# Two edits to a four-mixer kernel: the second block's sums of squares between the first tile's products, and four raw weight buffers in the output stage

## The chip, the cores and the metric

One core of a Trainium2 chip runs the whole program in one launch. The metric is the device time of the execution in microseconds (us). TensorE is PE in the views, VectorE is DVE, ScalarE is ACT, GpSimd is POOL, and SyncE (SP) issues most of the DMAs.

## The reference, cut to what matters

The input is x with 2048 tokens of width 1024. Two blocks are applied, all in float32. The first is an RWKV-7 mixer, the second a gated convolution beside dilated window attention. Cut to the two places that the change touches:

```python
h = x * rsqrt(mean(x * x, axis=-1) + 1e-6) * norm            # first block, start
x_r, x_w, x_k, x_v, x_a, x_g = (h + (shift(h) - h) * mu[i] for i in range(6))
r = x_r @ w_in[:, 0:1024]                                     # and k, v, g, w_lo, a_lo
...
mix = softmax(stack(lses), axis=0)                            # second block, end
o = einsum('gbsh,gbshd->bshd', mix, stack(outs))
y = concat([y_conv, o * silu(z_attn)], axis=-1)
x = x + y @ w_out                                             # 2048 x 1024 by 1024 x 1024
```

## The kernel before, in words

The kernel keeps everything transposed, features on the 128 partitions and tokens along the free dimension, and runs stage after stage. Float32 products are made of three faster ones: each operand is split into a high part (a copy into the rounded type F32R) and a low part (the operand minus its high part), and `product_parts` (L116) gives high by high, high by low and low by high. Every weight tile therefore goes through three hands: a DMA brings it raw, ACT copies it into `w_hi`, and DVE subtracts to make `w_lo`; only then is the raw buffer free for the next DMA. Each engine runs its own program in order, and semaphores tie them together.

**First stage (`projection_programs`, L145).** The tokens are four blocks of 512, the features eight groups k of 128. For blocks 0 and 1, ACT squares each group (L357) into one of two buffers `sq`, and PE adds them over the features by a product with a matrix of ones into `var[b]` (L344); ACT may overwrite a buffer of `sq` once the sum two before it is done (`s_summed`). From `var[b]` ACT makes the inverse root (Ln at L364, Exp at L366) and DVE scales the block (L263). Blocks 2 and 3 are squared later, by POOL. The loop over the eight groups of block 0 runs on four engines: POOL takes the difference to the token before (L221), DVE blends (L269), ACT makes the high part (L350) and then squares the next group of block 1 (L357), and DVE makes the low part (L275), which lets the products with that group go (`s_x_lo`). On PE, all sixteen sums of blocks 0 and 1 stand ahead of the first product. After that come 128 output tiles of 24 products each (L331), (q, r) in the code, into two PSUM buffers `ps`; ACT copies a tile out (L394). After the loop ACT takes the inverse root of block 1 and then `weights(0, 2)` and `weights(0, 3)` (L370); DVE takes `weights(0, 2)` (L280), eight scalings of block 1, `weights(0, 3)`, and only then the first blend of the next quarter. In ACT's program the high part of that blend stands ahead of the copy of the first tile, and the third tile needs that copy.

There is one raw buffer `w` here; the DMA of weights j waits for `w_lo` of j - 1 (L207, L208).

**Last stage (`attention_and_output`, L2586).** The window attention ends, and the output product begins. Block b is 512 tokens, j one of eight output groups of 128 columns. Rows k of the first half (`FIRST`) come from the convolution, those of the second (`REST`) from the attention. For the latter DVE weights the three partial results (`weighted`, L2765), POOL adds them (L2714, L2716), PE turns them (`turn`, L2881), DVE gates (L2776), ACT makes the high part (L2939) and DVE the low part (L2780). The eight weight tiles are loaded in two raw buffers by turns, `w[j % 2]` (L2639): the load of j waits for `w_lo[j - 2]` (L2638). DVE's order for block 0 is written out by hand (L2821 to L2840): `weighted(0,0)`, `weights(1)`, `weighted(0,1)`, `weights(2)`, then gates, weightings and `weights(3)` to `weights(5)` by turns, and at the end `weights(6)`, `weights(7)`, then `small(2)`, the shares of block 1, which wait for `part(2)`. PE's order for block 0 is six `FIRST` halves, each waiting for its `w_lo[j]`, with turns between, then the wait for all of `y_lo`, six `REST` halves, with `turn(1, 0)` after the fifth and `turn(1, 1)` after the sixth, then tiles 6 and 7.

SP's order after the attention is: the load of `z`, weights 3, the convolution's block 1, weights 4 to 7, the wait that all attention results are stored (`outputs_stored`), three loads of the residual `res` (L2660), the partial results `part(2)` and `part(3)` (L2655). Then, for each tile, its store and the load of the residual three tiles on.

Of the kernel before, what the change touches and what calls it, by code (L numbers as in the profile page):

```python
# [16 lines left out]
KT = D // 128  # L17
# [127 lines left out]
def projection_programs(sems, buffers, src, h, gain, vec, w_in, proj):  # L145
# [172 lines left out]
    def tensor(pe):  # L318
        def body(q, r, last):
            i, j, e = r % 2, r % KT, r // KT % 2  # L320
            if j == 0 and (q or r):
                pe.wait_ge(s_x_lo, q * PER + (r + KT + 2))
            if r < KT:
                pe.wait_ge(s_w_lo, q * KT + (j + 2))
            pe.wait_ge(s_ps_free, q * PER + (r + 1))
            for k in range(KT):
                if q == 0 and r == 0:
                    pe.wait_ge(s_x_lo, k + 3)
                parts = product_parts(w_hi[:, j, k, :], w_lo[:, j, k, :], x_hi[e][:, k, :], x_lo[e][:, k, :])
                for m, (wp, xp) in enumerate(parts):  # L330
                    mm = pe.matmul(ps[i][:], wp, xp, start=k == 0 and m == 0,  # L331
                                   stop=k == KT - 1 and m == len(parts) - 1)
            mm.then_inc(s_mm, 1)
            if q == 0 and r in (KT - 1, 2 * KT - 1):
                b = 2 + r // KT
                pe.wait_ge(s_part, (2 * KT - 1) * (b - 1))
                pe.matmul(var[b][:], ones[:], sq[1][:], start=True, stop=True).then_inc(s_total, 1)

        pe.wait_ge(s_ones, 2)
        for b in range(2):  # L340
            for k in range(KT):
                n = b * KT + k
                pe.wait_ge(s_square, n + 1)
                pe.matmul(var[b][:], ones[:], sq[n % 2][:], start=k == 0, stop=k == KT - 1).then_inc(s_summed, 1)  # L344
        blocks(pe, body)

    def scalar(act, beside):
# [2238 lines left out]
def attention_and_output(nc, window, buffers, partial, z_gate, y_conv, w_out, residual, dst, ident):  # L2586

    NG, NB, BANKS, RING = len(DILATIONS), T // 512, 6, 3
    with ExitStack() as c:
# [7 lines left out]
        def sem(n):  # L2597
            return sems.new(f"mo_{n}")
# [3 lines left out]
        prod = [sb(f"prod{i}", [128, NG, HEADS, DH]) for i in range(2)]  # L2602
        z = sb("z", [128, CB, 512])
        y2 = [sb(f"y2{i}", [128, CB, 128]) for i in range(2)]
        res, out = ([sb(f"{n}{i}", [128, 512]) for i in range(RING)] for n in ("res", "out"))
        part = [sb(f"part{i}", [128, 2, NG, HEADS, DH + 2]) for i in range(2)]
        w_hi, w_lo = ([sb(f"{n}0", [128, KT, 128], F32R)] + rest for n, rest in zip(("w_hi", "w_lo"), later))
        y_hi, y_lo = ([sb(f"{n}0", [128, KT, 512], F32R), rest] for n, rest in zip(("y_hi", "y_lo"), y1))
        conv = sb("conv", [128, CB, 512])
        w = [sb(f"w{i}", [128, KT, 128]) for i in range(2)]  # L2610
        top, tot, inv = (sb(n, [128, 2, HEADS]) for n in ("top", "tot", "inv"))
        e = [sb(f"e{i}", [128, 2, NG, HEADS]) for i in range(2)]
        ed = sb("ed", [128, 2, NG, HEADS])
        ps = [c.enter_context(nc.psum_tensor(f"mo_ps{i}", [128, 512], F32)) for i in range(BANKS)]
        turned = [c.enter_context(nc.psum_tensor(f"mo_turned{i}", [128, CB, 128], F32)) for i in range(2)]
        s_w, s_res, s_out = ([sem(f"{n}{i}") for i in range(k)] for n, k in (("w", 2), ("res", RING), ("out", RING)))
        s_part = [sem(f"part{i}") for i in range(2)]
        (s_w_hi, s_w_lo, s_conv, s_z, s_conv_hi, s_conv_lo, s_exp, s_low, s_small, s_weight, s_prod, s_add, s_turned,
         s_gated, s_hi, s_lo, s_mm, s_sum) = (sem(n) for n in (
# [14 lines left out]
        @block.sync  # L2634
        def _(sp):
            def load_w(j):
                if j >= 2:
                    sp.wait_ge(s_w_lo, j - 1)  # L2638
                sp.dma_start(w[j % 2][:], w_cols[:, :, quarter(j)]).then_inc(s_w[j % 2], 16)  # L2639

            def load_conv(b):
                if b:
                    sp.wait_ge(s_conv_lo, CB * b)
                sp.dma_start(conv[:], conv_v[:, :, cols(b)]).then_inc(s_conv, 16)

            def load_z(b):
                if b:
                    sp.wait_ge(s_gated, 4 * b)
                sp.dma_start(z[:], z_v[:, :, cols(b)]).then_inc(s_z, 16)

            def load_part(p):
                if p >= 2:
                    sp.wait_ge(s_prod, 2 * (p - 1))
                for i in range(2):
                    sp.dma_start(part[p % 2][:, i].rearrange("p g h e -> p g (h e)"),  # L2655
                                 part_v[:, 2 * p + i]).then_inc(s_part[p % 2], 16)

            def load_res(n):
                if n < NB * KT:
                    sp.dma_start(res[n % RING][:], res_v[:, n % KT, cols(n // KT)]).then_inc(s_res[n % RING], 16)  # L2660

            def beside(t):
                if t == NS - 8:
                    load_w(0)
                    load_conv(0)
                    load_w(1)
                if t == NS - 6:
                    dilated_read(sp)
                    outputs_stored(sp, NS - 8)
                    load_part(0)  # L2670
                    load_part(1)
                if t == NS - 4:
                    load_w(2)

            window_sync(sp, beside)
            window_read(sp)
            load_z(0)
            for j in range(3, KT):
                load_w(j)
                if j == 3:  # L2680
                    load_conv(1)
            outputs_stored(sp, NS)
            for n in range(RING):
                load_res(n)
            load_part(2)
            load_part(3)
            for b in range(NB):
                for j in range(KT):
                    n = b * KT + j
                    if j == 0 and b + 1 < NB:  # L2690
                        load_z(b + 1)
                    sp.wait_ge(s_sum, n + 1)
                    sp.dma_start(dst_v[:, j, cols(b)], out[n % RING][:]).then_inc(s_out[n % RING], 16)
                    load_res(n + RING)
                    if j == 2 and b + 2 < NB:
                        load_conv(b + 2)
                    if j == 3 and b + 2 < NB:
                        load_part(2 * b + 4)
                    if j == 6 and b + 2 < NB:
                        load_part(2 * b + 5)  # L2700
            for i in range(RING):
                sp.wait_ge(s_out[i], 16 * len(range(i, NB * KT, RING)))
# [16 lines left out]
        def _(dve):  # L2719
            def weights(j):  # L2720
                dve.wait_ge(s_w_hi, j + 1)
                dve.tensor_tensor(w_lo[j][:], w[j % 2][:], w_hi[j][:], ALU.subtract).then_inc(s_w_lo, 1)  # L2722

            def conv_low(b, k):
                dve.wait_ge(s_conv_hi, CB * b + k + 1)
# [57 lines left out]
            def total(b, j):  # L2783
                n = b * KT + j
                dve.wait_ge(s_mm, n + 1)
                dve.wait_ge(s_res[n % RING], 16 * (n // RING + 1))
                if n >= RING:
                    dve.wait_ge(s_out[n % RING], 16 * (n // RING))
                dve.tensor_tensor(out[n % RING][:], ps[n % BANKS][:], res[n % RING][:], ALU.add).then_inc(s_sum, 1)

            def piece(b, j):
                if j == 0:
# [126 lines left out]
        @block.scalar  # L2919
        def _(act):  # L2920
            def weights(j):
                act.wait_ge(s_w[j % 2], 16 * (j // 2 + 1))
                act.copy(w_hi[j][:], w[j % 2][:]).then_inc(s_w_hi, 1)

            def conv_high(b, k):
                if b >= 2:
                    act.wait_ge(s_mm, KT * (b - 1))
                act.wait_ge(s_conv, 16 * (b + 1))
                act.copy(y_hi[b % 2][:, k, :], conv[:, k, :]).then_inc(s_conv_hi, 1)

            def exponent(p):
                act.wait_ge(s_low, p + 1)
                if p >= 2:
                    act.wait_ge(s_prod, 2 * (p - 1))
                act.activation(e[p % 2][:], ed[:], ACT.Exp).then_inc(s_exp, 1)

            def high(b, i):
                act.wait_ge(s_gated, 4 * b + i + 1)
                act.copy(y_hi[b % 2][:, CB:KT, quarter(i)], y2[i % 2][:]).then_inc(s_hi, 1)  # L2939

            def beside(t):
                if t == NS - 7:
                    weights(0)
                if NS - 6 <= t < NS - 2:
                    conv_high(0, t - NS + 6)
                if t == NS - 4:
                    exponent(0)
                if t == NS - 2:
                    exponent(1)

            window_scalar(act, beside)
            for j in (1, 2, 3):
                weights(j)
            high(0, 0)
            weights(4)
            high(0, 1)
            weights(5)
            for i in (2, 3):
                high(0, i)
            weights(6)  # L2960
            weights(7)
            for b in range(1, NB):
                exponent(2 * b)
                for k in range(CB):
                    conv_high(b, k)
                exponent(2 * b + 1)
                for i in range(4):
                    high(b, i)
# [89 lines left out]
```

## Time and profile before

| what | value |
|---|---|
| times of three runs | 3108.91, 3105.56, 3090.75 us |
| median | 3105.56 us |
| the profiled execution's own time | 3103.45 us |
| its span | 3101.6 us |
| PE busy | 2881.4 us (93%) |
| DVE, ACT, POOL busy | 1603.5, 1082.7, 619.5 us |
| mean granted clock of TensorE | 0.975 |

The span is what the trace covers; the profiled execution's own time is 1.85 us more. A share of busy time is an average over stages with different limits, so each edit has to be read in the stretch where it acts: the first 110 us and the last 210 us.

### The profile page before, as it was taken

What the parts mean: (1) busy time and instruction counts of PE and PEld (TensorE: products, weight loads), DVE (VectorE), ACT (ScalarE), POOL (GpSimd) and SP (SyncE); (2) the same over time, 40 slices, a digit from 0 to 9 for tenths busy, and PEclk for the clock granted to TensorE, in tenths of its full rate; (3) what the DMA queues carried; (4) which work ended last, traced back from release to release, by engine and by line L of the source; (5) the groups of instructions that cost most, each with busy time, mean ns of one, the idle gap of its engine ahead of it and who ended that gap; (6) DMA issues with size and microseconds to landing.
All of it is one profiled execution on the core that took longest, in us unless ns stands there. A gap on an engine that the chain in (4) does not pass through costs nothing. (4 is left out here: it accounts for less than half of the span.)

```text
span 3101.6 us, 77931 instructions
## 1 busy us (share of the span) xinstructions
PE 2881.4 (93%) x34698; PEld 2361.3 (76%) x34698; DVE 1603.5 (52%) x2628; ACT 1082.7 (35%) x2003; POOL 619.5 (20%) x417
## 2 busy tenths in 40 slices
PE   7999999999878888888888999999999999999899
PEld 4887888887467777777787778888877887777677
DVE  5533232432267777777763663222377304777762
ACT  4223332322645445454453441001122113556310
POOL 5522222210023232232321120000000001332320
PEclk9999999999989999999998999999999999999999
DMA  5123331211653232332306763111111226225472
GB/s 174 62 78 116 104 107 48 95 48 57 214 152 98 79 105 74 96 97 78 108 18 191 225 181 83 34 41 41 40 63 62 89 90 232 71 90 180 155 247 85
DMA packets 342221, 326.15 MB, mean 105 GB/s; under 512 B 14159, under 2 KB 254159, under 8 KB 341248
## 3 DMA queue, kind: packets, MB, share of 16 engines
q1 hardware_dynamic: 313296, 261.72, 27.9%
q10 hardware_dynamic: 24480, 47.21, 4.3%
q0 software_dynamic: 4112, 12.25, 1.5%
q8 instruction: 274, 4.49, 0.6%
q14 instruction: 59, 0.48, 0.1%
HBM read 203.18 MB, written 122.64 MB: 105 GB/s over the span
## 5 line engine op out<-in xcount | busy, mean ns | idle before, releaser
L331 PE MATMUL pj_ps<-pj_x_hi,pj_w_hi 128*128 128x512 f32 x1024 | 402.7, 393 | 11.4 <-DVE pj_w_lo L280 6.7
L331 PE MATMUL pj_ps<-pj_x_hi,pj_w_lo 128*128 128x512 f32 x1024 | 400.0, 391 | 0.0
L331 PE MATMUL pj_ps<-pj_x_lo,pj_w_hi 128*128 128x512 f32 x1024 | 400.0, 391 | 0.0
L2017 PE MATMUL dm_ps<-h_hi,dm_w_hi 128*128 128x512 f32 x896 | 279.5, 393 | 0.0
L2017 PE MATMUL dm_ps<-h_hi,dm_w_lo 128*128 128x512 f32 x896 | 275.9, 389 | 0.0
L2017 PE MATMUL dm_ps<-h_lo,dm_w_hi 128*128 128x512 f32 x896 | 275.8, 389 | 0.0
L221 POOL TENSOR_TENSOR pj_x<-h 128x512 f32<-128x512 f32 x128 | 166.9, 1305 | 487.3 <-DVE pj_x_lo L275 438.8
L275 DVE TENSOR_TENSOR pj_x_lo<-pj_x,pj_x_hi 128x512 fp32r<-128x512 f32 x128 | 91.6, 715 | 321.5 <-ACT pj_x_hi L350 321.3
L331 PEld LDWEIGHTS pj_ps<-pj_x_hi,pj_w_hi 128*128 128x128 f32 x1024 | 193.2, 189 | 55.4 <-DVE pj_w_lo L280 9.3
L331 PEld LDWEIGHTS pj_ps<-pj_x_lo,pj_w_hi 128*128 128x128 f32 x1024 | 193.4, 189 | 41.3 <-issue 1.0
L331 PEld LDWEIGHTS pj_ps<-pj_x_hi,pj_w_lo 128*128 128x128 f32 x1024 | 193.2, 189 | 40.5
L2017 PEld LDWEIGHTS dm_ps<-h_hi,dm_w_hi 128*128 128x128 f32 x896 | 168.2, 188 | 38.6 <-issue 4.3
L2017 PEld LDWEIGHTS dm_ps<-h_hi,dm_w_lo 128*128 128x128 f32 x896 | 168.2, 188 | 35.0
L2017 PEld LDWEIGHTS dm_ps<-h_lo,dm_w_hi 128*128 128x128 f32 x896 | 168.2, 188 | 34.9
L2442 DVE CUSTOM_DVE_ANT_0 wa_sc<-wa_sps,wa_table 128x256 f32<-128x256 f32 (+2 forms) x360 | 115.5, 358 | 68.5 <-PE wa_sps L2499 68.5
L2563 ACT ACTIVATE wa_p<-wa_sc,wa_ob 128x256 f32<-128x256 f32 (+2 forms) x384 | 145.9, 453 | 2.8 <-DVE wa_ob L2442 2.6
L1108 DVE TENSOR_TENSOR rw_w<-rw_ps,rw_cst 128x512 f16<-128x512 f32 x160 | 106.8, 686 | 63.8 <-PE rw_ps L1304 62.2
L2531 PE MATMUL wa_ops<-wa_vt,wa_pt 128*64 128x65 f32 (+1 forms) x2560 | 134.4, 233 | 1.4 <-DVE wa_pt L2455 0.6
L965 ACT CAST rw_x<-rw_ps 128x512 f16<-128x512 f32 x160 | 95.5, 597 | 111.1 <-PE rw_ps L1319 109.4
L2531 PEld LDWEIGHTS wa_ops<-wa_vt,wa_pt 128*64 128x64 f32 (+1 forms) x2560 | 99.7, 136 | 42.5 <-issue 27.5
L1862 POOL MEMSET dm_out<- 128x16 f32 x4 | 0.5, 128 | 638.2 <-DMA z_gate<-dm_out 638.2
L350 ACT CAST pj_x_hi<-pj_x 128x512 fp32r<-128x512 f32 x128 | 79.4, 620 | 118.3 <-DVE pj_x L269 74.0
(268 smaller groups left out, 5893.4 us busy)
## 6 DMA issues: line engine op xcount, KB each, us to landing
proj<-pj_out ACTq DMA_DIRECT2D x128, 256.0 KB, 2.5
pj_w<-w_in SPq DMA_DIRECT2D x32, 512.0 KB, 4.3
proj<-lr_out SPq DMA_DIRECT2D x32, 512.0 KB, 5.8
dm_w<-w_out SPq DMA_DIRECT2D x32, 512.0 KB, 5.3
dm_w<-w_in SPq DMA_DIRECT2D x30, 512.0 KB, 4.9
partial<-wa_ob SPq DMA_DIRECT2D x48, 264.0 KB, 2.2
mo_part<-partial SPq DMA_DIRECT2D x16, 792.0 KB, 9.1
wa_vt<-v_rows SPq DMA_DIRECT2D x44, 260.0 KB, 3.2
```

What stands on the lines that cost most here:

```text
L221: pool.tensor_tensor(x[k % 2][:], h[:, k, t0:t0 + QT], h[:, k, t0 + 1:t0 + QT + 1], ALU.subtract).then_inc(s_diff, 1)
L275: dve.tensor_tensor(x_lo[i][:, k, :], x[k % 2][:], x_hi[i][:, k, :], ALU.subtract).then_inc(s_x_lo, 1)
L331: mm = pe.matmul(ps[i][:], wp, xp, start=k == 0 and m == 0, stop=k == KT - 1 and m == len(parts) - 1)
L350: act.copy(x_hi[quarter % 2][:, k, :], x[k % 2][:]).then_inc(s_x_hi, 1)
L965: act.copy(wide(x16, g), PS[:, XB[g], :])
L1108: f.did(dve.tensor_tensor(w16[:, g], bank(XB[g], CHUNK), merge_mask(l), ALU.mult), "w_sb")
L1862: pool.memset(out[i][hv][:, :, :, DH:DH + 1], 1.0).then_inc(s_one, 1)
L2017: last = pe.matmul(PS[:, 2 * i + b, :], wp, hp[:, k, t0:t0 + 512], start=k == 0 and m == 0, stop=k == KT - 1 and m == len(parts) - 1)
L2442: last = dve.tensor_tensor_reduce(sc[u % 2][:, jj, m, 0:w], S_PS[u % 2][m][:, jj, 0:w], (first[0] if t < EARLY else table[g])[:, h, col:co ...
L2531: last = pe.matmul(O_PS[hf][Q, col:col + DH + 1], pt[pair % 2][0:rows, m, k, Q], vt[i % NV][0:rows, (DH + 1) * h:(DH + 1) * (h + 1)], star ...
L2563: last = act.activation(p[u % 2][:, jj, m, 0:w], sc[u % 2][:, jj, m, 0:w], ACT.Exp, bias=ob[t % NO][:, h, DH + 1:DH + 2], scale=-1.0)
```

## The change

First edit: PE issues only block 0's eight sums ahead of the tiles. The sum of block 1's group k is issued in the first tile, right behind that tile's products with group k. The tile's own signal is given before the last sum.

Second edit: `res` and `out`, six buffers of 128x512, become one tensor `both`; four of the six, in two pairs, are two more raw weight buffers. The eight weights use the buffers 0, 1, 0, 2, 3, 1, 0, 2. So the loads of weights 3 and 4 wait for no `w_lo`, those of 5, 6 and 7 for `w_lo[1]`, `w_lo[2]` and `w_lo[3]`. On SP `outputs_stored` moves ahead of these loads, the convolution's block 1 comes after weights 5 and no longer after weights 3, and ahead of the first residual a wait for all eight `w_lo` is added, since a residual lands where raw weights were. The first addition on DVE has the same wait.

```diff
@@ first stage, tensor(pe)
                     mm = pe.matmul(ps[i][:], wp, xp, start=k == 0 and m == 0,
                                    stop=k == KT - 1 and m == len(parts) - 1)
-            mm.then_inc(s_mm, 1)
+                if q == 0 and r == 0:
+                    if k == KT - 1:
+                        mm.then_inc(s_mm, 1)
+                    square_sum(1, k)
+            if q or r:
+                mm.then_inc(s_mm, 1)
...
+        def square_sum(b, k):
+            n = b * KT + k
+            pe.wait_ge(s_square, n + 1)
+            pe.matmul(var[b][:], ones[:], sq[n % 2][:], start=k == 0, stop=k == KT - 1).then_inc(s_summed, 1)
+
         pe.wait_ge(s_ones, 2)
-        for b in range(2):
-            for k in range(KT):
-                n = b * KT + k
-                pe.wait_ge(s_square, n + 1)
-                pe.matmul(var[b][:], ones[:], sq[n % 2][:], start=k == 0, stop=k == KT - 1).then_inc(s_summed, 1)
+        for k in range(KT):
+            square_sum(0, k)
@@ last stage
-        res, out = ([sb(f"{n}{i}", [128, 512]) for i in range(RING)] for n in ("res", "out"))
+        both = sb("res_out", [128, 2 * RING, 512])
+        res, out = ([both[:, RING * m + i] for i in range(RING)] for m in range(2))
...
+        raw = [w[0][:], w[1][:]]
+        raw += [both[:, i:i + 2].rearrange("p i (k c) -> p (i k) c", c=128) for i in (2, 4)]
+        RAW_OF = (0, 1, 0, 2, 3, 1, 0, 2)
...
             def load_w(j):
-                if j >= 2:
-                    sp.wait_ge(s_w_lo, j - 1)
-                sp.dma_start(w[j % 2][:], w_cols[:, :, quarter(j)]).then_inc(s_w[j % 2], 16)
+                before = [i for i in range(j) if RAW_OF[i] == RAW_OF[j]]
+                if before:
+                    sp.wait_ge(s_w_lo, before[-1] + 1)
+                sp.dma_start(raw[RAW_OF[j]], w_cols[:, :, quarter(j)]).then_inc(s_w[RAW_OF[j]], 16)
...
             load_z(0)
+            outputs_stored(sp, NS)
             for j in range(3, KT):
                 load_w(j)
-                if j == 3:
+                if j == 5:
                     load_conv(1)
-            outputs_stored(sp, NS)
+            sp.wait_ge(s_w_lo, KT)
             for n in range(RING):
                 load_res(n)
             load_part(2)
...
                 dve.wait_ge(s_res[n % RING], 16 * (n // RING + 1))
+                if n == 0:
+                    dve.wait_ge(s_w_lo, KT)
...
             def weights(j):
-                act.wait_ge(s_w[j % 2], 16 * (j // 2 + 1))
-                act.copy(w_hi[j][:], w[j % 2][:]).then_inc(s_w_hi, 1)
+                act.wait_ge(s_w[RAW_OF[j]], 16 * RAW_OF[:j + 1].count(RAW_OF[j]))
+                act.copy(w_hi[j][:], raw[RAW_OF[j]]).then_inc(s_w_hi, 1)
```

The remaining lines only rename (`raw[RAW_OF[j]]` for `w[j % 2][:]`, `res[...]` for `res[...][:]`).

## Rows read from the trace of the kernel before

**Rows 1.** The page's first part: busy time of each engine, share of the span, instructions.
```profile
PE 2881.4 (93%) x34698; PEld 2361.3 (76%) x34698; DVE 1603.5 (52%) x2628; ACT 1082.7 (35%) x2003; POOL 619.5 (20%) x417
```

**Rows 2.** Timeline, first stage, ACT: start, duration, what [idle before <-releaser].
```profile
27.29 0.62 ACT L350 CAST pj_x_hi<-pj_x 128x512 fp32r<-128x512 f32 x1 [0.96 <-DVE pj_x L269]
...
40.76 0.66 ACT L364 ACTIVATE pj_var<-pj_var,pj_eps 128x512 f32<-128x512 f32 x1 [0.45 <-PE pj_var L344]
...
44.22 1.05 ACT L370 CAST pj_w_hi<-pj_w 128x1024 fp32r<-128x1024 f32 x1 [2.19 <-DMA pj_w<-w_in]
```

**Rows 3.** Timeline, first stage, DVE.
```profile
23.80 0.69 DVE L275 TENSOR_TENSOR pj_x_lo<-pj_x,pj_x_hi 128x512 fp32r<-128x512 f32 x1
...
40.34 0.69 DVE L275 TENSOR_TENSOR pj_x_lo<-pj_x,pj_x_hi 128x512 fp32r<-128x512 f32 x1 [0.68 <-ACT pj_x_hi L350]
45.31 1.23 DVE L280 TENSOR_TENSOR pj_w_lo<-pj_w,pj_w_hi 128x1024 fp32r<-128x1024 f32 x1 [4.28 <-ACT pj_w_hi L370]
46.45 5.35 DVE L263 SCALAR_TENSOR_TENSOR h<-h,vec,pj_var 128x512 f32<-128x512 f32 x8
51.71 2.05 DVE L280 TENSOR_TENSOR pj_w_lo<-pj_w,pj_w_hi 128x1024 fp32r<-128x1024 f32 x1
```

**Rows 4.** Timeline, first stage, PE: sums of squares (L344), products (L331).
```profile
24.35 2.07 PE L344 MATMUL pj_var<-pj_out,pj_ones 128*128 128x512 f32 x2 [3.00 <-ACT pj_out L357]
...
34.82 1.12 PE L344 MATMUL pj_var<-pj_scaled,pj_ones 128*128 128x512 f32 x2 [0.98 <-ACT pj_scaled L357]
...
39.73 1.41 PE L331 MATMUL pj_ps<-pj_x_hi,pj_w_hi 128*128 128x512 f32 x1
...
55.70 0.47 PE L331 MATMUL pj_ps<-pj_x_hi,pj_w_hi 128*128 128x512 f32 x1 [3.20 <-ACT pj_out L394]
```

**Rows 5.** Waits, 2890 to 2985 us: us in total, times, longest.
```profile
ACT mo_w_hi L2923 <- DMA mo_w<-w_out: 9.8, 3, 5.9
...
PE mo_ps L2870 <- DVE mo_w_lo L2722: 5.3, 4, 2.6
...
DVE mo_top L2733 <- DMA mo_part<-partial: 3.6, 1, 3.6
...
DVE mo_w_lo L2722 <- ACT mo_w_hi L2923: 0.3, 1, 0.3
```

**Rows 6.** Timeline, last stage, DVE.
```profile
2909.53 2.25 DVE L2765 TENSOR_TENSOR mo_prod<-mo_part,mo_e 128x1536 f32<-128x1536 f32 x1
2911.70 1.21 DVE L2722 TENSOR_TENSOR mo_w_lo<-mo_w,mo_w_hi 128x1024 fp32r<-128x1024 f32 x1
...
2925.75 2.36 DVE L2722 TENSOR_TENSOR mo_w_lo<-mo_w,mo_w_hi 128x1024 fp32r<-128x1024 f32 x2 [0.26 <-ACT mo_w_hi L2923]
2931.75 0.19 DVE L2733 TENSOR_TENSOR mo_top<-mo_part 128x16 f32<-128x16 f32 x1 [3.64 <-DMA mo_part<-partial]
```

**Rows 7.** Timeline, last stage, SP's DMA issues.
```profile
2897.39 0.38 SPq L2639 DMA_DIRECT2D mo_w<-w_out  x1
...
2920.49 1.34 SPq L2660 DMA_DIRECT2D mo_res<-x2T  x3
```

**Rows 8.** DMA issues, 2895 to 2912 us: KB each, us to landing.
```profile
partial<-wa_ob SPq DMA_DIRECT2D x1, 264.0 KB, 3.1
```

**Rows 9.** The chain that ended last, from 2500 us on: start, duration, what.
```profile
2922.36 9.36 DMA mo_part<-partial
...
2952.11 9.62 DMA mo_res<-x2T
...
2964.53 19.36 PE mo_ps L2870 x84
```

**Rows 10.** Timeline, last stage, PE: the turns of block 1.
```profile
2940.88 0.60 PE L2881 MATMUL mo_turned<-basic,mo_prod 128*128 128x128 f32 x4
...
2953.47 0.66 PE L2881 MATMUL mo_turned<-basic,mo_prod 128*128 128x128 f32 x4 [2.61 <-POOL mo_prod L2716]
```

**Rows 11.** Windows: us, busy of PE, PEld, DVE, ACT, POOL, granted clock, DMA share, GB/s.
```profile
2950.00:2960.00 10.00, 7.39 (x28) 5.67 (x27) 6.75 (x9) 1.25 (x2) 5.86 (x4) 0.83 0.98 366
```

More of the change, by code:

```diff
@@ L2615, in attention_and_output @@
         turned = [c.enter_context(nc.psum_tensor(f"mo_turned{i}", [128, CB, 128], F32)) for i in range(2)]
-        s_w, s_res, s_out = ([sem(f"{n}{i}") for i in range(k)] for n, k in (("w", 2), ("res", RING), ("out", RING)))
+        s_w, s_res, s_out = ([sem(f"{n}{i}") for i in range(k)] for n, k in (("w", 4), ("res", RING), ("out", RING)))
         s_part = [sem(f"part{i}") for i in range(2)]
@@ L2659, in load_res @@
                 if n < NB * KT:
-                    sp.dma_start(res[n % RING][:], res_v[:, n % KT, cols(n // KT)]).then_inc(s_res[n % RING], 16)
+                    sp.dma_start(res[n % RING], res_v[:, n % KT, cols(n // KT)]).then_inc(s_res[n % RING], 16)
             def beside(t):
@@ L2692, in _ @@
                     sp.wait_ge(s_sum, n + 1)
-                    sp.dma_start(dst_v[:, j, cols(b)], out[n % RING][:]).then_inc(s_out[n % RING], 16)
+                    sp.dma_start(dst_v[:, j, cols(b)], out[n % RING]).then_inc(s_out[n % RING], 16)
                     load_res(n + RING)
@@ L2721, in weights @@
                 dve.wait_ge(s_w_hi, j + 1)
-                dve.tensor_tensor(w_lo[j][:], w[j % 2][:], w_hi[j][:], ALU.subtract).then_inc(s_w_lo, 1)
+                dve.tensor_tensor(w_lo[j][:], raw[RAW_OF[j]], w_hi[j][:], ALU.subtract).then_inc(s_w_lo, 1)
             def conv_low(b, k):
@@ L2786, in total @@
                 dve.wait_ge(s_res[n % RING], 16 * (n // RING + 1))
+                if n == 0:
+                    dve.wait_ge(s_w_lo, KT)
                 if n >= RING:
                     dve.wait_ge(s_out[n % RING], 16 * (n // RING))
-                dve.tensor_tensor(out[n % RING][:], ps[n % BANKS][:], res[n % RING][:], ALU.add).then_inc(s_sum, 1)
+                dve.tensor_tensor(out[n % RING], ps[n % BANKS][:], res[n % RING], ALU.add).then_inc(s_sum, 1)
             def piece(b, j):
```

## The prediction

> **What bounds the kernel now.** I read the page's busy times first: PE is busy 93% of the span, no other engine much over half [rows 1]. So a change pays where PE stands still or runs at the lower clock, and costs where it makes PE stand longer. Next come the timelines of the engines in the stretch of each edit, read for who releases PE. In the first stage the products start at 39.73 us, two tiles run, then PE stands 3.20 us until ACT has copied the first tile out; the third tile starts at 55.70 [rows 4]. The copy is late because of a chain on ACT and DVE: the cast of weights 2 waits for its DMA until 44.22 [rows 2], DVE takes these weights at 45.31, scales block 1 from 46.45, takes weights 3 at 51.71 [rows 3], and only then makes the blend whose high part stands ahead of the copy on ACT. From 55.70 on PE sets the pace. In the last stage I read the table of waits and then the chain. ACT waits 9.8 us for raw weights, PE 5.3 us for `w_lo`, but DVE only 0.3 us for the cast between the two [rows 5]. The chain runs through the landing of `part(2)` (9.36 us), later through a residual (9.62 us), to PE's second block at 2964.53, from where products follow each other every 19.36/84 = 0.23 us [rows 9].
>
> **First edit: sums between products.** Nothing is added or removed; eight sums move. A sum costs 1.12 us at the full clock and 2.07 us at the lower one [rows 4], three products 0.7 us and twice that, 1.4. The products that started at 39.73 now start group by group, the first when its low part is done at 23.80 + 0.69 = 24.49, the last at 40.34 + 0.69 = 41.03 [rows 3]. So the first tile ends at about 45 us; it used to end a tile (24 products, 5.5 us) ahead of 55.70 - 3.20, at 47. That gain of PE is lost at once, since the third tile waits for ACT's copy, which the chain above sets, and that chain starts with a DMA.
>
> What the move costs is in that chain. The last sum was done before ACT's Ln at 40.76 [rows 2]; now it stands behind the products with group 7, which wait for 41.03. Adding products and sum at either clock, Ln starts at 42.9 to 44.5. Besides, ACT itself is slowed in the loop: it may overwrite a buffer of `sq` only after the sum two before, and that sum now stands behind products that wait for a low part. The high part at 27.29 had 0.96 us of idle time ahead of it [rows 2], so the square in front of it ran from 25.71 to 26.33. That square needs the sum of group 0: 24.49 + 1.4 + 2.07, both at the lower clock of the row at 24.35, is 27.96, or 2.25 us late, and 1.3 us of it reaches the high part and with it DVE's low part. Once the clock is up, products and sum take 1.8 us in a loop of 0.98 + 1.12 = 2.1 us [rows 4], so no more is lost, but for the passage where ACT also casts weights 1 (1.05 us), some 0.7. The loop ends 1.3 to 2.0 us later and Ln starts at 44.2 to 46.5. Ln and Exp take 1.3 us. ACT is then free at 45.5 to 47.8, and the cast at 44.22, ahead of which ACT idled 2.19 us [rows 2], is 1.3 to 3.6 us late. `w_lo[2]`, the scalings, the DMA of weights 3, the copy and the third tile follow it. Bounds: at best 0, the loop doesn't slip and the clock is up; it can't be below, because the raw weights don't land earlier (their DMA waits for `w_lo[1]`, which the loop can only delay). At worst 3.6. I take **2.5 us**, the upper half, since PE pauses some 2 to 3 us ahead of group 6, where DVE makes `w_lo[1]`, and the row at 24.35 shows the lower clock behind a pause of 3.00. PE's idle time before the third tile grows from 3.2 to about 8 us; I count nothing more for it.
>
> **Second edit: four raw buffers.** The loads of weights 4 to 7 no longer wait for the weights before the last. What would that release? PE waits for `w_lo[2]` to `w_lo[5]`. But DVE has weights 4 in its program behind the weighting at 2909.53, which runs 2.25 us, and takes them the moment that is over, at 2911.70, with no idle time ahead [rows 6]; its whole wait for casts in this stretch is 0.3 us [rows 5]. ACT's 9.8 us of waiting is covered by DVE's queue. Gain: **0**; the far bound is the whole 5.3 us.
>
> The Trainium skill (Trainium Kernel Development and Optimization, Best Practices) advises double-buffering so that DMAs overlap compute. By it ACT's 9.8 us of waiting call for more buffers, and this edit would gain the 5.3 us; by DVE's 0.3 us the buffers were not what PE waited for, and it gains nothing.
>
> `outputs_stored` now stands ahead of weights 3. The last store, issued just before 2895, lands 3.1 us after its issue [rows 8], at 2898.0; weights 3 were issued at 2897.39 [rows 7]. The load is about 0.6 us late. DVE's queue covers that as it covers ACT's waits: cost 0, at most 0.6. The convolution's block 1 goes out about 1 us later; its low parts stand behind `small(2)`, after 2931.75.
>
> The new wait is the dear part. SP now issues the first residual when `w_lo[7]` is done. Weights 6 and 7 stand last in DVE's hand-written order and end at 2925.75 + 2.36 = 2928.11 [rows 6]; nothing above moves them. The first residual went out at 2920.49 [rows 7], so it and all behind it on SP's queue, `part(2)`, `part(3)` and `z`, leave 7.6 us later. Who waits: DVE idled 3.64 us for `part(2)` until 2931.75 [rows 6], so there is no slack. Behind `small(2)` on DVE stand the low parts of the convolution, the weighting of block 1 and the first additions; behind the weighting POOL's sums and PE's turns. One load of weights that was in flight ahead of the residuals is out of the way; its 512 KB at 366 GB/s [rows 11] are 1.4 us, of which 0 to all may be given back. So `part(2)` lands 6.2 to 7.6 us later; I take 7.0. PE turned block 1 at 2940.88 without waiting [rows 10] and gets there at the same time now: it stands about 7 us. It also stood 2.61 us at 2953.47, waiting for the same chain of DVE and POOL [rows 10], so the chain moves as a whole and PE's faster arrival takes nothing up. Cost **7.0 us**. Bounds: 3.6 if the 2.61 us are taken up after all, 9.3 if the clock's fall in the gap (1.7 us, rival C) comes on top.
>
> **Sum.** 2.5 + 7.0 = 9.5 us on top of the profiled execution's own 3103.45 (its span and 1.85 us around it): 3113.0. That execution is 2.1 us under the median of the three runs, 3105.56, and these spread over 18 us.
>
> **The rivals.** *A, the loads were the bound: faster.* Place: the `w_lo` that PE waits for in the first halves. If these come as soon as raw weights do, PE's 5.3 us go, `w_lo[7]` comes early enough that the residuals aren't held, and the time is 3103.45 - 5.3 = 3098. For it: ACT's 9.8 us. Against: DVE's queue without a gap. It decides if DVE, reaching weights 4 at 2911.70, would have found the cast not done. *B, the delays don't reach PE: no change.* If the sums keep up at the full clock (0) and the parts, with the queue before them empty, land so much faster that only 0 to 3 us are left: 3103 to 3106. Against: 9.36 us of landing with DVE idle at its end. *C, the clock makes it dearer.* In the window around PE's gap of 2.61 us the granted clock is 0.83 over 10 us [rows 11], that is 3.4 us at 1.2 GHz instead of 2.4, which loses 1.7 us. If the new gap of 7 us and the longer one before the third tile each add such a stretch that nothing covers: 9.5 + 3.4, or 3116.4. In the sum it counts nothing, because PE waits for the DVE chain afterwards anyway and a slower PE only shortens that wait, and the third tile starts behind a gap already.
>
> The Trainium skill (TensorE: Matmul & The Clock Gate, Why this matters for your kernels) asks for no idle gaps between bursts of products, since the clock falls in them. The window of rows 11 agrees; by that rule alone C would be the outcome, at 3116.4.
>
> **How the numbers follow.** The forecast has 0.60, A 0.12 (3098), B 0.14 (3103 to 3106), C 0.14 (3116 to 3118). The forecast's own range is the unknown costs, 0 to 3.6 plus 3.6 to 9.3, so 3107 to 3116. With A, B and C and a few us for the spread of runs on the upper side it is 3098 to 3122. About 1% (31 us) is what a measurement of this kernel can tell from no change. None of the cases comes near it on either side: faster 0.01, within 0.96, slower 0.03, for something that I don't see.
>
> **What would show it.** First stage: products between sums from 24.5 us on; Ln at 44 to 46.5; the cast of weights 2 held by ACT's own work and no longer by the DMA; the third tile at 57 to 59 us. If it starts at 55.7 or before, that step is wrong. Last stage: weights 4 and 5 issued within 1 us of weights 3, their casts earlier, yet `w_lo[4]` still right behind the same weighting at about 2911.7 plus the shift of the first stage; the first residual right behind the last `w_lo`; DVE idle about 10 us ahead of `small(2)`; the first turn of block 1 with a wait of about 7 us. If `w_lo[4]` comes 3 us sooner, A holds; if that first turn waits under 3 us, B. If the time moves while these two stretches don't, the whole working is wrong.

## The result and the profile after

The changed kernel takes 3110.89 us (median of 10 runs, 3103.68 to 3124.66), the one before 3102.09 us (10 runs, 3090.75 to 3115.3). The ratio is 1.0036, with a 95% interval of 1.002 to 1.0052: some 11 us slower by the ratio and 8.8 by the medians. The forecast was 3113.0 us. The profiled execution has a span of 3109.1 us, 7.5 more than before. The whole span is a blunt tool here, so each place is read against a mark of its own: in the last stage the start of DVE's first weighting, 2894.46 us before and 2892.66 after.

**First stage.** The timeline of the changed kernel, ACT, in the loop over the groups and behind it (start, duration, what, idle before and releaser):

```profile
28.29 0.63 ACT L364 ACTIVATE pj_scaled<-h 128x512 f32<-128x512 f32 x1 [2.25 <-PE pj_var L347]
...
45.02 0.66 ACT L371 ACTIVATE pj_var<-pj_var,pj_eps 128x512 f32<-128x512 f32 x1 [2.63 <-PE pj_var L347]
45.72 0.58 ACT L373 ACTIVATE pj_var<-pj_var 128x512 f32<-128x512 f32 x1
46.21 1.04 ACT L377 CAST pj_w_hi<-pj_w 128x1024 fp32r<-128x1024 f32 x1
```

The square of group 2 waits 2.25 us for a sum that stands behind products, Ln starts at 45.02 instead of 40.76, and the cast of weights 2 comes straight behind Exp, with no idle time, where it waited 2.19 us for its DMA before [rows 2]. PE in the same stage:

```profile
24.87 0.77 PE L331 MATMUL pj_ps<-pj_x_hi,pj_w_hi 128*128 128x512 f32 x1 [7.26 <-DVE pj_x_lo L275]
...
41.13 0.50 PE L331 MATMUL pj_ps<-pj_x_hi,pj_w_hi 128*128 128x512 f32 x1 [2.13 <-DVE pj_x_lo L275]
41.93 1.02 PE L347 MATMUL pj_var<-pj_scaled,pj_ones 128*128 128x512 f32 x2
...
57.64 0.76 PE L331 MATMUL pj_ps<-pj_x_hi,pj_w_hi 128*128 128x512 f32 x1 [7.18 <-ACT pj_out L401]
```

The products start 15 us sooner, and the third tile waits 7.18 us instead of 3.20 [rows 4] and starts 1.94 us later.

**Last stage.** The table of waits of the changed kernel, 2893 to 2990 us (in total, times, longest), answers to rows 5:

```profile
DVE mo_top L2746 <- DMA mo_part<-partial: 11.1, 1, 11.1
...
PE mo_turned L2896 <- POOL mo_prod L2729: 9.9, 4, 6.7
ACT mo_w_hi L2938 <- DMA mo_res_out<-w_out: 7.7, 2, 7.5
...
PE mo_ps L2885 <- DVE mo_w_lo L2735: 5.3, 4, 2.6
...
DVE mo_w_lo L2735 <- ACT mo_w_hi L2938: 0.5, 2, 0.3
```

ACT waits 2 us less for raw weights and PE exactly as long as before for `w_lo`, 5.3 us. DVE's wait for `part(2)` went from 3.6 to 11.1 us. SP and DVE, to be read beside rows 6 and 7:

```profile
2895.59 1.01 SPq L2651 DMA_DIRECT2D mo_res_out<-w_out  x2
...
2905.53 0.37 SPq L2651 DMA_DIRECT2D mo_res_out<-w_out  x1
2926.37 1.29 SPq L2672 DMA_DIRECT2D mo_res_out<-x2T  x3
```

```profile
2907.72 2.24 DVE L2778 TENSOR_TENSOR mo_prod<-mo_part,mo_e 128x1536 f32<-128x1536 f32 x1
2909.89 1.21 DVE L2735 TENSOR_TENSOR mo_w_lo<-mo_res_out,mo_w_hi 128x1024 fp32r<-128x1024 f32 x1
...
2925.13 1.22 DVE L2735 TENSOR_TENSOR mo_w_lo<-mo_res_out,mo_w_hi 128x1024 fp32r<-128x1024 f32 x1
2937.44 0.19 DVE L2746 TENSOR_TENSOR mo_top<-mo_part 128x16 f32<-128x16 f32 x1 [11.10 <-DMA mo_part<-partial]
```

The last raw weights are under way at 2905.53, and nothing on DVE moves: weights 4 come right behind the weighting, as in rows 6. SP then stands 20 us and issues the residuals at 2926.37, when `w_lo[7]` ends (2925.13 + 1.22). Counted from the first weighting, that is 33.7 us instead of 26.0. PE and the chain:

```profile
2945.97 1.12 PE L2896 MATMUL mo_turned<-basic,mo_prod 128*128 128x128 f32 x4 [6.67 <-POOL mo_prod L2729]
...
2959.11 0.66 PE L2896 MATMUL mo_turned<-basic,mo_prod 128*128 128x128 f32 x4 [1.38 <-POOL mo_prod L2729]
...
2970.40 0.50 PE L2885 MATMUL mo_ps<-mo_y_hi,mo_w_hi 128*128 128x512 f32 x1 [1.94 <-DVE mo_y_lo L2793]
```

```profile
2928.18 9.24 DMA mo_part<-partial
...
2957.61 9.99 DMA mo_res_out<-x2T
...
2970.40 20.96 PE mo_ps L2885 x84
```

The first turn of block 1, which waited for nothing in rows 10, waits 6.67 us; the second half of block 1's first tile starts 77.7 us behind the first weighting instead of 70.1 [rows 9], 7.7 later. Then 84 products take 20.96 us instead of 19.36, 1.6 us more. The windows of 10 us from their start, first the changed kernel, then the one before, show a stretch at the lower clock (1.2 GHz) in the changed one, by a granted clock of 0.83 against 1.00 (us, then busy time of PE, PEld, DVE, ACT, POOL, granted clock, DMA share, GB/s):

```profile
2970.40:2980.40 10.00, 10.00 (x37) 8.09 (x38) 9.48 (x15) 2.31 (x5) 2.91 (x2) 0.83 0.85 307
```
```profile
2964.53:2974.53 10.00, 10.00 (x44) 8.27 (x45) 9.48 (x15) 2.32 (x5) 2.91 (x2) 1.00 0.86 317
```

From the first weighting to the end of the span it takes 216.4 us, before 207.1: 9.3 us. With the 1.9 us of the first stage that is 11.2. The span grew by less because the part between third tile and first weighting took 2835.0 us here and 2838.8 before; in the executions below it lies anywhere from 2827 to 2856, whatever the kernel does at its ends.

### The profile page after: what moved, and what is told of

The parts are those of the page before. It is cut to its first block and busy times, and to the rows that moved or that the text cites. A ratio compares the mean times of both kernels' runs of the same rounds, so it can differ in the third digit from the quotient of the medians.

```text
span 3109.1 us, 77931 instructions
## 1 busy us (share of the span) xinstructions
PE 2886.8 (93%) x34698; PEld 2368.5 (76%) x34698; DVE 1601.7 (52%) x2628; ACT 1081.9 (35%) x2003; POOL 620.0 (20%) x417
## 5 line engine op out<-in xcount | busy, mean ns | idle before, releaser
L331 PE MATMUL pj_ps<-pj_x_hi,pj_w_hi 128*128 128x512 f32 x1024 | 404.6, 395 | 24.3 <-DVE pj_x_lo L275 12.7
L331 PE MATMUL pj_ps<-pj_x_lo,pj_w_hi 128*128 128x512 f32 x1024 | 400.7, 391 | 0.0
L331 PE MATMUL pj_ps<-pj_x_hi,pj_w_lo 128*128 128x512 f32 x1024 | 400.4, 391 | 0.0
L331 PEld LDWEIGHTS pj_ps<-pj_x_hi,pj_w_hi 128*128 128x128 f32 x1024 | 193.5, 189 | 74.0 <-issue 16.4
L331 PEld LDWEIGHTS pj_ps<-pj_x_lo,pj_w_hi 128*128 128x128 f32 x1024 | 193.7, 189 | 40.9 <-issue 1.2
L331 PEld LDWEIGHTS pj_ps<-pj_x_hi,pj_w_lo 128*128 128x128 f32 x1024 | 193.6, 189 | 40.5
```

The lines of the kernel that those rows point to most:

```text
L331: mm = pe.matmul(ps[i][:], wp, xp, start=k == 0 and m == 0, stop=k == KT - 1 and m == len(parts) - 1)
```

## The experiments

Each run gives a ratio to the kernel before on the same chip, and its profile the two marks: the start of the third tile, and the time from the first weighting to the end of the span ("last stage").

| run | ratio, 95% interval | third tile, us | last stage, us |
|---|---|---|---|
| before | 1 | 55.70 | 207.1 |
| changed | 1.0036 (1.002 to 1.0052) | 57.64 | 216.4 |
| e1_sums_only | 1.0007 (0.999 to 1.0023) | 57.98 | 207.4 |
| e2_buffers_only | 1.0027 (1.0006 to 1.0048) | 56.03 | 214.5 |
| e3_parts_first | 0.9986 (0.9965 to 1.0008) | 58.76 | 204.6 |
| e4_sum_ahead | 1.0021 (1.0002 to 1.004) | 56.08 | 216.0 |
| e11_wait_only | 1.0028 (1.0016 to 1.0041) | 56.71 | 216.5 |
| e5_copy_first | 1.0003 (0.9987 to 1.002) | 51.95 | 204.6 |
| e6_sums_copy_first | 1.0011 (0.9994 to 1.0029) | 53.89 | 207.5 |
| e7_parts_two_buffers | 0.9983 (0.9963 to 1.0003) | 55.93 | 203.2 |
| e8_order_two_buffers | 0.9988 (0.9973 to 1.0003) | 56.56 | 201.0 |
| e9_order_four_buffers | 0.9985 (0.9969 to 1.0001) | 55.66 | 197.7 |
| e10_order_and_copy | 0.9976 (0.9961 to 0.9992) | 53.12 | 197.9 |

The runs are described below. In e5, e6 and e10 ACT's copy of the first tile is moved, and the third tile with it. The ratios of e1, e3 and e5 to e9 can't be told from no change: what these runs show, they show in the marks, from one execution each.

The last mark has a spread of its own, and part of it is the clock's. In block 0 PE runs twelve products behind a wait of about 2.6 us for `w_lo[4]` and twelve behind one of 1.9 us for `w_lo[5]`. The windows of these two groups, first the kernel before, then the changed one (columns as above):

```profile
2912.97:2917.41 4.44, 4.44 (x13) 3.49 (x14) 1.62 (x1) 0.00 (x0) 2.68 (x2) 0.62 0.40 118
2919.92:2922.79 2.87, 2.87 (x12) 2.31 (x13) 0.54 (x1) 0.00 (x0) 0.00 (x0) 1.00 0.56 169
```
```profile
2911.16:2914.06 2.90, 2.90 (x13) 2.31 (x14) 1.64 (x1) 0.00 (x0) 2.70 (x2) 1.00 0.01 4
2916.57:2921.03 4.46, 4.46 (x13) 3.45 (x14) 0.55 (x1) 0.00 (x0) 0.00 (x0) 0.62 0.00 0
```

A group takes 2.9 us at a granted clock of 1.00 and 4.5 us at 0.62. By the spacing of their products, the first group is the slow one in the kernel before, e1 and e6, the second in the changed kernel, e2, e5, e7 and e11, both in e3 and e4, neither in e8 to e10, where DVE has another order. A slow first group makes the turn behind it, DVE's gate and `w_lo[5]` some 1.6 us later, and with two raw buffers the last load of weights, and all behind it on SP, waits for `w_lo[5]`. So e5, whose last stage is that of the kernel before, issues the residuals 24.5 us behind the first weighting and not 26.0, has `part(2)` 2.3 us sooner and takes 204.6 us, where e1 and e6 take 207.4 and 207.5. The four runs with the wait in front of the partial results take 214.5 to 216.5 us, clear of all these.

**e1_sums_only** is the kernel before with the first edit alone.

> Only the first edit. Theory: third tile starts 1.9 us later than before (55.7 to 57.6), tile 4 and later some 3 us later because of a longer stretch at the lower clock, of which PE's waits for w_lo later in the stage take up about 2; last stage as before, 207 us from the first weighting to the end of the span. Time +0.5 to +3 us, not told from no change. Rival (the first edit alone makes the whole +11): +8 or more, and the last stage as before.

Third tile of this run:

```profile
57.98 0.77 PE L331 MATMUL pj_ps<-pj_x_hi,pj_w_hi 128*128 128x512 f32 x1 [7.20 <-ACT pj_out L401]
```

The mark moves by 2.3 us, the last stage stays, and the time can't be told from no change. The rival, 8 us or more, falls: the interval ends at 7. The tiles after that are later by a little more: ACT copies the fourth at 71.98, in the changed kernel at 71.59, before at 68.51.

**e2_buffers_only** is the kernel before with the second edit alone.

> Only the second edit. Theory: the first stage as before (third tile at 55.7), the first residual issued right after the last w_lo, DVE idle 11 us for part(2), first turn of block 1 waits 6 to 7 us, 216 us from the first weighting to the end of the span instead of 207; time +7.5 to +10 us. Rival (earlier raw weights help and the first edit is to blame): 203 us or less, time -4 us.

Its DVE and PE:

```profile
2937.41 0.19 DVE L2739 TENSOR_TENSOR mo_top<-mo_part 128x16 f32<-128x16 f32 x1 [11.33 <-DMA mo_part<-partial]
```
```profile
2945.94 1.12 PE L2889 MATMUL mo_turned<-basic,mo_prod 128*128 128x128 f32 x4 [6.96 <-POOL mo_prod L2722]
...
2969.82 0.50 PE L2878 MATMUL mo_ps<-mo_y_hi,mo_w_hi 128*128 128x512 f32 x1 [1.38 <-DVE mo_y_lo L2786]
```

The first stage is as before and the last has the whole delay of 7.4 us. So the second edit makes most of the result. The slow stretch in the 84 products is missing here: they take 19.38 us. Against e5, where the same group of block 0 is slow, the delay is 9.9 us.

**e11_wait_only** asks whether it is the four loads, the shared memory or the bare wait.

```diff
             outputs_stored(sp, NS)
+            sp.wait_ge(s_w_lo, KT)
             for n in range(RING):
                 load_res(n)
```

> The kernel before with nothing added but the wait for all eight w_lo ahead of the first residual on SP; two raw buffers. Theory (the wait alone makes the cost of the second edit): the first residual some 8 us later, DVE idle 10 to 11.5 us for part(2), the first turn of block 1 waits 6 to 7 us, 214 to 217 us from the first weighting to the end of the span; time +6 to +10 us. Rival (four loads at once or the shared memory of raw weights and residuals cost): under 210 us.

```profile
2928.51 0.19 DVE L2734 TENSOR_TENSOR mo_top<-mo_part 128x16 f32<-128x16 f32 x1 [11.06 <-DMA mo_part<-partial]
```

With two raw buffers and everything else as before, the one wait gives 216.5 us and a ratio of 1.0028. That is the second edit's cost; loads and memory add nothing that shows.

**e3_parts_first** keeps the changed kernel and takes the partial results out from behind the wait.

```diff
+            load_part(2)
+            load_part(3)
             sp.wait_ge(s_w_lo, KT)
             for n in range(RING):
                 load_res(n)
-            load_part(2)
-            load_part(3)
```

> The changed kernel with the loads of part(2) and part(3) ahead of SP's new wait; the residuals still behind it. Theory (what costs is the partial results behind the wait, not the residuals): DVE's idle time ahead of small(2) falls from 11 us to under 1, the first turn of block 1 waits for nothing, the last stage falls from 216 to 203 to 207 us; time 9 to 13 us under the changed kernel, so at or just under the one before. Rival (the residuals are what is late): the last stage stays above 213 us.

```profile
2910.17 4.97 SPq L2667 DMA_DIRECT2D mo_part<-partial  x4
2932.15 1.28 SPq L2672 DMA_DIRECT2D mo_res_out<-x2T  x3
```
```profile
2932.04 0.18 DVE L2746 TENSOR_TENSOR mo_top<-mo_part 128x16 f32<-128x16 f32 x1
```
```profile
2944.92 0.60 PE L2896 MATMUL mo_turned<-basic,mo_prod 128*128 128x128 f32 x4
```

The residuals still go out behind `w_lo[7]`, but DVE no longer waits for `part(2)` at all and PE turns without a wait (no bracket in their rows), and the last stage takes 204.6 us: 11.8 under the changed kernel. It is also 2.5 under the one before, where DVE idled 3.64 us [rows 6], but e5 has 204.6 without this order, so a gain on the kernel before isn't shown by this run. What was late were the partial results, not the residuals.

**e7_parts_two_buffers** does the same without the second edit: `load_part(2)` behind weights 5, `load_part(3)` behind weights 6.

```diff
+                if j == 5:
+                    load_part(2)
+                if j == 6:
+                    load_part(3)
...
-            load_part(2)
-            load_part(3)
```

> The kernel before, two raw buffers and DVE's order as they were, with part(2) and part(3) loaded between the last weights. Theory (the order of SP's queue is what counts, not the buffers): DVE's wait for part(2) goes from 3.6 us to under 1, and from the first weighting to the end of the span it takes 203 to 206 us, as in the run with the changed kernel's buffers and the partial results first (204.6). Rival (the buffers helped there): 207 us or more.

203.2 us, as forecast: the gain of e3 on the changed kernel is one of SP's order, and the buffers had no part in it. Against e5, where the same group of block 0 is slow, it is 1.4 us.

**e4_sum_ahead** takes up the first edit: each sum ahead of the products with its group.

```diff
                 if q == 0 and r == 0:
+                    square_sum(1, k)
                     pe.wait_ge(s_x_lo, k + 3)
...
-                    square_sum(1, k)
```

> The changed kernel with each sum of block 1 ahead of the first tile's products with its group instead of behind them. Theory (the sums' place behind the low part delays Ln): the square of group 2 of block 1 waits under 0.3 us instead of 2.25, Ln starts at 41 to 42 instead of 45.0, the cast of weights 2 waits for its DMA again, the third tile starts at 55.5 to 56. Time 0 to 3 us under the changed kernel. Rival (the products in between slow the loop by PE's occupation or the memory): Ln stays at 44 or later.

Its ACT:

```profile
42.40 0.66 ACT L371 ACTIVATE pj_var<-pj_var,pj_eps 128x512 f32<-128x512 f32 x1 [1.68 <-PE pj_var L347]
43.09 0.58 ACT L373 ACTIVATE pj_var<-pj_var 128x512 f32<-128x512 f32 x1
44.64 1.05 ACT L377 CAST pj_w_hi<-pj_w 128x1024 fp32r<-128x1024 f32 x1 [0.96 <-DMA pj_w<-w_in]
```

Ln starts 2.6 us sooner than in the changed kernel, a little later than forecast; the cast waits for its DMA again, and the third tile is at 56.08, where it stands without the edit (55.7 to 56.7 in six executions). The place of the sums behind the products is the cost. PE idles 7.00 us there all the same, for the copy: the early tiles win nothing.

**e5_copy_first** moves ACT's copy of the first tile ahead of the high part that waits for DVE's blend, in the kernel before, and **e6_sums_copy_first** does it with the first edit.

```diff
-            if at := next_input(q, r, last):
+            first_tile = q == 0 and r == 0
+            if not first_tile and (at := next_input(q, r, last)):
                 high(*at)
...
                 act.copy(out_sb[o][:], ps[i][:]).then_inc(s_ps_free, 1)
+            if first_tile:
+                high(*next_input(q, r, last))
```

> The kernel before, with ACT's copy of the first tile ahead of the high part of the next quarter's first blend. Theory (the third tile waits for that copy, and the copy for the chain of weights): the third tile starts at 52 to 53 us instead of 55.7 with no wait for the copy, later waits for w_lo take back a part; the first stage ends 0 to 3 us earlier. Rival (something else holds the third tile, w_lo[2] or the second PSUM buffer): it starts at 55 or later.

> The same copy ahead, with the first edit. Theory (the first edit's delay sits in the chain from Ln to the cast of weights 3, and the copy now stands right behind that cast): third tile at 54 to 55, still 1.5 to 2.5 us after that of the run without the first edit; the edit has no use here either. Rival (with the copy out of the way the earlier first tile pays): third tile at 51 or before.

PE of e5, from the third tile on:

```profile
51.95 0.47 PE L331 MATMUL pj_ps<-pj_x_hi,pj_w_hi 128*128 128x512 f32 x1
...
59.72 0.47 PE L331 MATMUL pj_ps<-pj_x_hi,pj_w_hi 128*128 128x512 f32 x1 [2.08 <-ACT pj_out L395]
77.13 0.50 PE L331 MATMUL pj_ps<-pj_x_hi,pj_w_hi 128*128 128x512 f32 x1 [0.81 <-DVE pj_w_lo L280]
84.62 0.50 PE L331 MATMUL pj_ps<-pj_x_hi,pj_w_hi 128*128 128x512 f32 x1 [1.75 <-DVE pj_w_lo L280]
```

The third tile starts at 51.95 with no wait. By the eighth 0.5 us is left: ACT copies it at 90.39 us, before at 90.91; the second tile's copy and then `w_lo` are late next. In e6 the third tile starts at 53.89, 1.9 us behind e5: the first edit is late by the same amount with the copy out of the way. Ratios 1.0003 (0.9987 to 1.002) and 1.0011 (0.9994 to 1.0029): no change.

**e8_order_two_buffers and e9_order_four_buffers** test the claim that DVE's order, and not the loads, made PE wait for `w_lo`. Both load the partial results early; e8 has two raw buffers (it is e7 with this order), e9 the second edit's four.

```diff
                 gate(0, i)
+                if i == 1:
+                    weights(4)
                 if i < 2:
                     weighted(0, i + 2)
-                if i < 3:
-                    weights(i + 3)
+                if i == 0:
+                    weights(3)
+                if i == 1:
+                    weights(5)
                 low(0, i)
```

> The kernel before with two raw buffers; part(2) and part(3) are loaded between the last weights, and DVE takes weights 4 and 5 around the fourth weighting instead of behind it. Theory (DVE's order and not the raw buffers made PE wait): PE's waits for w_lo fall from 5.3 us to about 1.5, DVE no longer waits for part(2), and from the first weighting to the end of the span it takes 198 to 202 us instead of 207; time -5 to -9 us. Rival (the loads bind): PE's waits for w_lo stay at 4 us or more, 203 to 205 us.

> The same order on DVE with the second edit's four raw buffers (first stage as before), partial results ahead of SP's new wait. Theory (the buffers themselves bring next to nothing): within 1.5 us of the run with two buffers, from the first weighting to the end of the span. Rival (with DVE's order mended the loads are the next bound, and four buffers pay): 2 us or more under it.

PE's waits in e8 (in total, times, longest):

```profile
PE mo_ps L2876 <- DVE mo_w_lo L2724: 1.7, 3, 0.9
```

With two buffers PE's waits for `w_lo` fall from 5.3 to 1.7 us and the last stage from e7's 203.2 to 201.0: DVE's order was the bound, as forecast. The time was expected 5 to 9 us lower, and the interval of its ratio goes from 8.4 us lower to 0.9 higher. Four buffers bring 3.3 us more (e10, with four too, has 197.9), so "the buffers bring nothing" falls once the order is mended. Where they bring it, in e8, SP and DVE, then DVE of e9:

```profile
2930.88 0.89 SPq L2655 DMA_DIRECT2D mo_part<-partial  x2
2932.01 0.37 SPq L2639 DMA_DIRECT2D mo_w<-w_out  x1
```
```profile
2942.20 1.23 DVE L2724 TENSOR_TENSOR mo_w_lo<-mo_w,mo_w_hi 128x1024 fp32r<-128x1024 f32 x1 [2.74 <-ACT mo_w_hi L2929]
```
```profile
2922.25 1.22 DVE L2728 TENSOR_TENSOR mo_w_lo<-mo_res_out,mo_w_hi 128x1024 fp32r<-128x1024 f32 x1
```

With two buffers weights 7 go out at 2932.01, when `w_lo[5]` is done, behind the partial results; DVE waits 2.74 us for their cast, ahead of `small(2)`, where block 1's chain begins. With four they are there in time. In e9 the partial results also leave behind all weights and not between them, and no run takes the two apart.

**e10_order_and_copy** is e9 with ACT's copy of e5, the first edit left out.

> Four raw buffers, partial results first, DVE's order mended, and ACT's copy of the first tile ahead; the first edit left out. Theory: last stage 197 to 199 us as without the copy's move, first stage's last product at 755 to 756.5; time -6 to -12 us against before. Rival (the gains are not additive or are lost between the stages): within 3 us of before.

3090.96 us beside 3096.86 for the kernel before on that chip, ratio 0.9976 (0.9961 to 0.9992): faster than both kernels, by 5.9 us in the medians, just under the 6 to 12 expected, and by 7.4 in the ratio. The last stage is 9.2 us shorter than before (207.1 - 197.9), and the interval, which is 2.5 to 12 us, holds that without anything from the copy.

## Why the prediction held, and where it did not

**The chain of the first edit** held link by link. The square was expected 2.25 us late and waited 2.25; Ln was expected at 44.2 to 46.5 and came at 45.0; the cast hangs on ACT's own work; e4 took the sums out from behind the products, and the third tile's delay was gone. The third tile was expected 2.5 us later: 1.9 in the changed kernel, 2.3 and 3.1 in e1 and e3, against the one before; about 2.0 between the mean of the three (58.1) and of six executions without the edit (56.1). The reason given for the upper half was wrong: PE pauses 2.13 us ahead of group 6, but the sum there takes 1.02 us, so the clock had not fallen.

**"I count nothing more" for PE's longer idle time ahead of the third tile** was a term set to nothing that has a size here. The fourth tile's copy is 3.1 us later, not 1.9. The windows of 10 us from the start of the third tile show why, first the changed kernel, then the one before (columns as above):

```profile
57.64:67.64 10.00, 10.00 (x32) 8.03 (x33) 7.59 (x7) 3.46 (x5) 9.60 (x7) 0.70 0.49 150
```
```profile
55.70:65.70 10.00, 9.99 (x37) 8.12 (x38) 7.40 (x7) 3.46 (x5) 9.60 (x7) 0.83 0.55 153
```

The clock stays at its lower level longer, and some six products more take 0.43 us instead of 0.23: 1.2 us. The longer idle time alone doesn't explain it: e1, after 7.20 us, has 0.70 too, but e3, after 7.19, has 0.80 and e4, after 7.00, has 0.78, while e7, without the edit, has 0.70 after 3.97. Whether all 3 us last to the end of the stage can't be told: its last product starts at 757.1 to 758.3 us in the three executions with the edit, and at 755.1 to 759.3 in six without.

**"Gain: 0" for the raw buffers** held to the tenth: PE's wait for `w_lo` is 5.3 us before and after. Rival A was wrong for this kernel as it stands; its mechanism shows behind another order (e9). The store's wait moved ahead of weights 3, put at 0 to 0.6 us, cost nothing: these leave 2.9 us behind the first weighting before and after.

**The new wait** was put at 7.0 us, 6.2 to 7.6 for the landing of `part(2)`. Counted from the first weighting it lands at 44.8 instead of 37.3 us, 7.5 later; its landing took 9.24 us instead of 9.36, so next to nothing of the 1.4 us that an emptier queue might give back came. That the size fits is in part luck: before, the first group of block 0 was the slow one, in the changed kernel the second. Against e5, with the second, `part(2)` lands 9.8 us later. e11 shows that the wait alone does it, e3 that `part(2)` and not the residuals carries it. That PE's gaps take nothing up held too: 2.61 and 0.50 us of waiting became 6.67, 1.38 and 1.94, and block 1 moved by 7.7.

**The clock (rival C)** came true in part. The forecast held that a slower PE only shortens its wait for DVE. That failed in two places. From 2970 us on PE no longer waits for DVE: the gap ahead of the second half of block 1's first tile, 1.94 us in the changed kernel and 2.03 in e11, is followed by 84 products in 20.96 us; with 1.38 in e2 and 1.75 in e4 they take 19.38 and 19.34. This adds 1.6 us in two of the four executions with the wait and in none of the nine others. That the longer wait brought it is argued from these only. And in block 0 DVE waits for PE: in e4 both groups are slow, `w_lo[7]` ends 35.2 us behind the first weighting and not 33.7, and `part(2)` lands at 46.2 and not 44.8.

So the sum was 2.5 + 7.0 where the marks give 1.9 + 7.7 and 1.6 of clock: within 2 us, with the first term too large, the second too small and the clock's share missing. That 3110.89 us lies 2 us from 3113.0 says less: the ten times of the changed kernel spread over 21 us. The prediction's 1% (31 us) as what can be told from no change was too wide: ten runs of each kernel gave an interval of 1.002 to 1.0052, which excludes it.

## What to carry to other kernels

A wait put on the queue that issues the DMAs holds every load behind it, also those that have nothing to do with its reason; before adding one, list what is queued there, and send what somebody will wait for ahead of it. More buffers help only if the consumer of the buffered thing is ever found waiting: the cast waited 9.8 us for loads here, but the engine behind the cast only 0.3, and a gain showed once that engine's order was mended. Work moved forward on the busiest engine is lost if the next thing it needs comes from a chain elsewhere, and it costs if something on that chain was put behind it.

## What the runs showed of the hardware

Two things had not been expected. The clock's fall can't be read off the length of one gap: behind the same two waits of 2.6 and 1.9 us in block 0, the same products ran at a granted clock of 0.62 and 1.00 in the kernel before and at 1.00 and 0.62 in the changed one, and both groups were slow in e3 and e4. One such stretch costs 1.6 us, and where another engine waits for these products it moves what that engine releases. And the part of the program between the two edits, the same code everywhere, took 2827 us in e11 and 2856 in e8: executions differ by more in the middle than either edit moves, and a few us are seen only against a mark nearby.
